# Gated delta rule: how far the backward direction runs behind the forward one

**Profiler page.** One profiled execution on the slowest core, in us unless ns is written; L12 is line 12 of the kernel. 1 busy time (PEld: TensorE's weight loads), 2 busy tenths in 40 slices (PEclk: granted clock), 3 DMA queues, 4 the chain that ended last, 5 costly groups with the idle time before them and its releaser, 6 DMA issues.

```text
span 4518.5 us, 51429 instructions
## 1 busy us (share of the span) xinstructions
PE 4047.1 (90%) x22024; PEld 3400.1 (75%) x22024; DVE 2342.4 (52%) x2554; ACT 1080.9 (24%) x1560; POOL 1155.1 (26%) x579
## 2 busy tenths in 40 slices
PE   5899788888899999999879999986659899999997
PEld 3687677777778888888657777875547688888886
DVE  4373344454164445444376665599981544554443
ACT  3153233332131111111134333311111311111112
POOL 2111334443332222222321000022222422222224
PEclk7899899998999999999889999998879899999999
DMA  6511000001122221222222222232121011111111
GB/s 244 167 33 35 30 1 1 1 20 41 53 66 61 61 61 52 62 67 59 75 66 78 78 84 87 102 132 98 75 96 38 28 38 42 34 37 39 39 40 66
DMA packets 309548, 280.94 MB, mean 62 GB/s; under 512 B 8886, under 2 KB 285831, under 8 KB 305832
## 3 DMA queue, kind: packets, MB, share of 16 engines
q1 hardware_dynamic: 309320, 277.65, 18.8%
HBM read 219.94 MB, written 57.67 MB: 61 GB/s over the span
## 4 chain that ended last, share of the span: by engine, by line
PE 64%; DVE 16%; POOL 3%; issue 2%; ACT 2%; DMA 2%; SPq 0%; POOLq 0%; DVEq 0%; ACTq 0%
PE PS L670 47%; DVE piece L1784 8%; PE PS L1852 5%; PE PS L1169 2%; DVE piece L1203 2%; PE PS L1174 2%; PE PS L2025 1%; PE PS L1171 1%; DMA piece<-hyena_tokens 1%; DVE piece L2193 1%; DVE piece L1720 1%; POOL piece L1311 1%; PE PS L1625 1%; DVE piece L2221 1%; ACT piece L510 0%
## 5 line engine op out<-in xcount | busy, mean ns | idle before, releaser
L670 PE MATMUL PS<-piece,piece 128*128 128x512 f32 (+1 forms) x13896 | 2809.4, 362 | 78.0 <-POOL piece L545 35.8
L670 PEld LDWEIGHTS PS<-piece,piece 128*128 128x128 f32 x13896 | 2321.9, 191 | 538.1 <-issue 106.7
L653 POOL TENSOR_TENSOR piece<-piece,piece 128x1024 fp32r<-128x1024 f32 (+1 forms) x205 | 508.1, 2479 | 2574.2 <-ACT piece L647 2574.2
L1852 PE MATMUL PS<-piece,piece 128*128 128x256 f32 x1920 | 440.6, 391 | 128.3 <-DVE piece L2479 111.3
L1720 DVE SCALAR_TENSOR_TENSOR piece<-piece,piece,piece 128x1024 f32<-128x1024 f32 x352 | 534.8, 1519 | 12.6
L1852 PEld LDWEIGHTS PS<-piece,piece 128*128 128x128 f32 x1920 | 375.8, 197 | 188.2 <-DVE piece L2479 114.1
L1740 DVE SCALAR_TENSOR_TENSOR piece<-PS,piece,piece 128x1024 f32<-128x1024 f32 x224 | 187.8, 880 | 416.3 <-PE PS L670 416.3
L647 ACT ACTIVATE piece<-piece 128x1024 fp32r<-128x1024 f32 (+1 forms) x205 | 206.4, 1008 | 661.0 <-PE PS L670 613.5
L1717 DVE TENSOR_SCALAR piece<-piece,piece 128x1024 f32<-128x1024 f32 x44 | 35.8, 813 | 514.5 <-ACT piece L1667 514.5
L1203 DVE TENSOR_TENSOR piece<-piece,PS 128x512 f32<-128x512 f32 x188 | 126.5, 686 | 250.8 <-PE PS L1174 189.7
L1670 ACT ACTIVATE piece<-piece 128x1280 f32<-128x1280 f32 x44 | 56.1, 1274 | 607.5 <-DVE piece L1728 607.5
(11 more groups left out here) (239 smaller groups left out, 3495.3 us busy)
## 6 DMA issues: line engine op xcount, KB each, us to landing
piece<-in_l_ffn_up SPq DMA_DIRECT2D x88, 512.0 KB, 3.8
piece<-in_l_w_in SPq DMA_DIRECT2D x45, 512.0 KB, 3.7
piece<-in_l_ada_w SPq DMA_DIRECT2D x44, 512.0 KB, 5.1
piece<-in_l_ada_w SPq DMA_DIRECT2D x18, 1024.0 KB, 7.8
piece<-in_l_ffn_down SPq DMA_DIRECT2D x48, 384.0 KB, 3.0
piece<-filters_s SPq DMA_DIRECT2D x8, 2176.0 KB, 9.5
filters_s<-piece SPq DMA_DIRECT2D x64, 256.0 KB, 2.0
hyena_tokens<-piece SPq DMA_DIRECT2D x24, 640.0 KB, 4.0
```

Source lines behind the costliest of these rows:

```text
L653: eng.tensor_tensor(LO[i % 2][0][:, 0:n], RAW[i % raws][:, 0:n], HI[i % 2][1][:, 0:n], ALU.subtract)\
L670: m = eng.matmul(PS[:, bank + b, 0:n], w, x[:, a:a + n], start=first and n_ == 0, stop=last and n_ == 2)
L1852: m = eng.matmul(PS[:, bank, o * HC:(o + 1) * HC], M[i][o], rhs[i], start=i == 0, stop=i == 1)
```

**Starting point.**

- time, median of 3 runs: 4520.81 us (4518.41 to 4523.99)
- profiled execution, span: 4518.5 us
- PE busy: 4047.1 us (90%)
- DVE, ACT, POOL busy: 2342.4, 1080.9, 1155.1 us
- one stretch of one iteration, 664 to 723 us: PE 47.77, DVE 30.19, ACT 17.88, POOL 22.88 us busy

**Reference program.**

```python
def gated_delta_chunked(q, k, v, g, beta, s0):
    gcum = jnp.cumsum(to_chunks(g, N), axis=-1)
    decay = jnp.where(tri_incl, jnp.exp(...gcum_i - gcum_j...), 0.0)
    kb, vb = kc * bc[..., None], vc * bc[..., None]
    lmat = jnp.where(tri_strict, jnp.einsum('bnhik,bnhjk->bnhij', kb, kc) * decay, 0.0)
    sol = lax.linalg.triangular_solve(lmat + eye, concatenate([vb, kb * exp(gcum)]), ...)
    ...
    def step(s, xs):
        v_new = u_i - w_i @ s
        o = qd_i @ s + qk_i @ v_new
        s = s * cd_i[..., None, None] + kd_i^T @ v_new
        return s, o

o_f, s_f = gated_delta_chunked(q, k, v, g_f, beta_f, s0_f)
o_b, s_b = gated_delta_chunked(rev(q), rev(k), rev(v), rev(g_b), rev(beta_b), s0_b)
o = o_f + rev(o_b)
```

**Modification.** The lag is half an iteration, 11 stages, where it was 3. Nothing else differs; the table has 231 slots where it had 223.

```diff
             STAGES = ["start", "decay", "rates", "exps", "scores", "mask", "inverse"] + [f"{k}{v}" for v in LV for k in "ru"] + ["state", "new", "out"]
-            LAG = 3
+            LAG = len(STAGES) // 2
             POOL_AT_STAGE = ["u1", "u2", "u3", "u4"]
             SCHEDULE = []
             for slot in range(IT * len(STAGES) + LAG):
                 for d, at in ((0, slot), (1, slot - LAG)):
                     if 0 <= at < IT * len(STAGES):
                         SCHEDULE.append((STAGES[at % len(STAGES)], d, at // len(STAGES)))
```

**Estimate beforehand.** Bound: the longer half chain, r3 to out, plus in-order queueing, 59.4 us an iteration; 9.5 x 59.4 + 45 = 609 us against about 587, so +22, less perhaps 4 in iteration 0: 4538 us, range 4502 to 4565.

**After the run.** The edit cost 1.1% of the run time.

| | before | after |
|---|---|---|
| time, median of 4 runs | 4519.6 us | 4568.1 us (4562.8 to 4577.9) |
| ratio after / before, 95% interval | | 1.011 [1.0098, 1.0121] |
| profiled execution, span | 4518.5 us | 4576.1 us |
| PE, DVE, ACT, POOL busy | 4047.1, 2342.4, 1080.9, 1155.1 us | 4069.8, 2340.7, 1081.5, 1158.9 us |
| PE waits for POOL before an `r` matmul, whole delta rule | 36.3 us | 58.2 us |

The profiled execution after is the slowest of its four, 9.8 us above their median, so the two spans differ by 57.6 us and not by 48.5.

A forecast was written before the change was run, and what follows sets the result against it.

The forecast's parts named there:

- GpSimd's order: Backward r5 waits on GpSimd for two forward score products and its mask, about 1.3 us each: about 3.8 us an iteration.
- The steady iteration: One delta-rule iteration of both directions: 59.4 us forecast, against 57.0 us read for the kernel before.
- the two half chains: The longer half, r3 to out, sharing 11 slots: at least 26.3 us a half, so at least 52.6 us an iteration.
- `y2` behind VectorE's `out`: Backward y2 stands behind three VectorE operations of out: about 2 us an iteration.
- the decay matmuls: On TensorE they stand before or behind u3: about 1 us a half.
- The rival, that the directions mesh at 54 us an iteration: Delta-rule stretch takes 558 us, kernel ends at 4492 us; faster by over 0.2% was given chance 0.25.
- the ends: Only 9.5 iterations paired; each direction runs half an iteration alone at start or end, together about 45 us.
- a shorter first iteration: Iteration 0 of the delta rule, where GpSimd has extra work, may give back 4 us.

**Why the prediction had the way right and the size wrong.**

**The main cause.** With the lag at half an iteration, the backward direction's mask for its fifth level stands in GpSimd's queue behind the two products of the forward scores, and these wait for data that VectorE makes late. In a steady iteration TensorE stood still 4.0 us for it, and 0.9 us for a second mask; its waits for GpSimd in forward iterations 1 to 8 were 40.9 us, where they had been 16.1. Making each mask one level ahead, with nothing else changed, took the kernel from 4568.1 to 4516.9 us, level with the kernel before (ratio 0.9999, interval 0.9987 to 1.0010). The same edit with the old lag of 3 gains only 12.8 us (its first iteration is 11.9 us shorter, its steady ones are not), so it is not that the masks were worth 50 us in any kernel: the larger lag costs 48.5 us with late masks and 9.6 us with early ones. So the queueing on GpSimd is what makes about 39 of the 48.5 us.

**GpSimd's order: right in place, right in size.** The prediction said that the backward r5 would wait for three operations of about 1.3 us on GpSimd, 3.8 us an iteration. The trace shows that wait, 3.99 us, with operations of 1.04, 1.26 and 1.26 us, and taking it away brought 4.0 us a steady iteration (61.8 to 57.7). What the prediction left out is what else hangs on it. The fifth level's matmuls ran at a granted clock of 0.55 after the 4 us of idle (2.05 us for eight in place of 1.16). And in the first iteration masks stand behind four products of 2.9 us each; with early masks that iteration is 13.9 us shorter. How much the slow stretch alone costs is not shown: with early masks too the clock falls, to 0.62, in six of the eight steady iterations. The Trainium skill, TensorE: Matmul & The Clock Gate, section "HAM oscillation — how this bites in real kernels", names idle gaps of TensorE as what drops its clock to half rate; the stretch behind the 4 us gap agrees, the fall to 0.62 comes without such a gap (1.2 us was the longest just before it). On the queue, the Trainium skill, PSUM — Partial Sum Buffer, section "Engine vs sequencer instructions", says that the queues of ScalarE, VectorE and GpSimd are strict FIFO and that matmuls keep program order; the trace agrees, since GpSimd idled 15.49 us while a mask whose inputs had been there for the last 10 of them stood in its queue.

**The steady iteration: 59.4 us forecast, 61.8 measured; two terms mis-sized.** The forecast's parts (52.6 for the two half chains, 3.8 for the mask, 2 for `y2` behind VectorE's `out`, 1 a half for the decay matmuls) add to 60.4, not 59.4; that slip is 1 us. The term that was too small is the decay burst. In the kernel with early masks it holds the backward u3 by 2.0 us in one half: the input is there at 591.1, but u3 (L1174) starts at 593.12, behind the burst (L1149 to L1152).

```profile
590.25 1.02 PE L1149 MATMUL PS<-piece,piece 128*128 128x512 f32 x2
590.50 0.59 ACT L1291 ACTIVATE piece<-PS 128x512 f32<-128x512 f32 x1
...
592.22 1.06 PE L1152 MATMUL PS<-piece,piece 128*128 128x128 f32 x8
...
593.12 1.06 PE L1174 MATMUL PS<-piece,piece 128*128 128x128 f32 x8
```

In the other half it holds the forward r4 by 2.1 us (621.7, 623.79). The `y2` term was too large: TensorE waits 1.81 us before the backward r3, where before other `r` it waits 0.78 us, so about 1.0 us and not 2. With these sizes the parts are 52.6 + 4.0 + 1.0 + 4.1 = 61.7 us with late masks and 57.7 us with early ones, as measured. That is an estimate and not a proof, since it has no term for the slow clock.

Eight iterations came out 32.6 us longer than before. 22.5 us of that are longer waits of TensorE (74.4 to 96.9 us). The other 10 us are in the matmuls: TensorE is busy for 396.3 us in these iterations, before for 387.0, and for 387.3 with early masks, so they too go with the late masks. No run took the slow clock away alone.

**The rival, that the directions mesh at 54 us an iteration: it did not happen, and no gain was hidden.** Even with GpSimd's queue out of the way an iteration takes 57.7 us with lag 11, 57.7 in the kernel before, and 58.3 with lag 3 and early masks; where the clock stays full it is 57.0 us in the first two. The waits at the start of an iteration did vanish (26.4 us for the decay matmuls), but the levels that now run beside the other direction's start wait for their own chain instead: 33.0 us for `y` and 23.6 us for the transposed copy, none and 0.6 us with lag 3. With lag 3 the levels of one direction fill the latency of the other's, 4.6 us a pair of levels with TensorE always busy. The larger lag filled one gap and opened the other.

**The step that failed: the ends, and what they were compared with.** The prediction said that each direction runs half an iteration alone, 45 us together, and set its sum of 609 us (9.5 x 59.4 + 45) beside 587 us read for the kernel before. But 587 us was a window that leaves out the start and the end of the delta rule, which takes 605.2 us; and 45 us is just what 587 us leaves beyond 9.5 iterations of 57.0. So the whole +22 us came from the iterations (9.5 x 2.4), the ends added nothing, and a shorter first iteration took 4 us off. Measured, the forward direction is alone for 36.2 us at the start (from its first decay matmul to the backward one's) and the backward one for about 30 at the end, 66 us together. Like with like, the part from the last forward decay to the last backward `new` costs 20.5 us more (58.9 to 79.5): 26.6 us pass from one direction's last such matmul to the other's, where it was 9.2, and one direction alone leaves gaps that nothing fills. The first iteration gives back 5.8 us.

So the forecast for the delta rule was +18 us (iterations +22.8, ends none, first iteration -4) and the two traces show +47.4 (iterations +32.6, tail +20.5, first iteration -5.8). Of the 29 us between them about 20 are the ends and 10 the iterations, with the burst and the slower matmuls. The prediction had the direction and the queueing right. That it came as near as +17 us was in part luck: 609 us was 43 us short of the 652.6 measured and 587 us 18 us short of 605.2, and the two errors partly cancel. The measured +48.5 us is 2.8 times the forecast.

**Two readings of the trace that the runs corrected.** Putting the direction in its second half first on all engines gave 4547.6 us, not the 4510 to 4522 that followed from "the better half takes 27.6 us"; measured between like points (r4 to r4) the halves were 31.8 and 29.3 us, and the new order gave 29.4 us at full clock. And reordering TensorE alone cost 73 us more, 4641.3 us: the fifth level's matmul kept waiting for the same mask, now 5.15 us, and two transposes that the mask stage of the other direction needs stood behind it.

**What to carry to other kernels.**

When several engines walk one table in order, a shift between two chains also shuffles each engine's queue: look for cheap work with early inputs (a mask) that lands behind work with late inputs, and issue it earlier, before judging the shift. Two chains with the same work gain from a half-period shift only if what fills the gaps at one place did not fill gaps elsewhere; add up the bottleneck engine's waits by kind before and after. Compare a modelled stretch only with a measured one that begins and ends at the same points. Change the order of one engine only together with the engines that feed it.

**What was not expected of the hardware.**

TensorE's granted clock fell for some 3.5 to 4.5 us in most iterations whichever the order: to 0.55 after an idle gap of 4.0 us with lag 11, but also to 0.62 with early masks, where the longest gap just before it was 1.2 us. It cost about 1 us an iteration (57.0 and 56.9 us for the two steady iterations of that kernel at full clock, 57.9 to 58.1 us for the other six). In the kernel before, too, three of the eight took 57.0 us and the others 58.0 to 58.2. What sets it off there was not tried.
